# Pairs of experts taken from the two ends of the list of pairs in turn, in a mixture-of-experts layer

**Profiler page.** The page is one execution under the profiler, slowest core; times in us unless marked ns, Lnnn a source line. Parts: engine busy times, 40 slices in busy tenths (PEclk is TensorE's granted clock), DMA queues, the critical chain, the costliest instruction groups (busy, mean ns, idle before and its releaser), DMA issues.

```text
span 1636.6 us, 53929 instructions
## 1 busy us (share of the span) xinstructions
PE 1441.6 (88%) x22298; PEld 911.6 (56%) x22299; DVE 626.5 (38%) x1872; ACT 250.9 (15%) x679; POOL 324.9 (20%) x510
## 2 busy tenths in 40 slices
PE   5998995778886887999999999999999999998985
PEld 2544443555544554666666666666666666654553
DVE  1255698565636421333332233323223323322221
ACT  2222223333311000111000111100111100000000
POOL 1200000000002221223223222322322223222221
PEclk8999996889986898999999999999999999998997
DMA  9654104000035799797979799999999999999993
GB/s 369 210 197 154 52 1 154 1 17 13 1 126 218 293 414 415 271 410 281 411 283 412 282 411 400 402 412 404 403 409 412 409 410 412 412 412 416 411 415 125
DMA packets 88507, 477.14 MB, mean 292 GB/s; under 512 B 10612, under 2 KB 21848, under 8 KB 39256
## 3 DMA queue, kind: packets, MB, share of 16 engines
q1 hardware_dynamic: 72480, 454.49, 67.8%
q0 software_dynamic: 15568, 21.79, 6.2%
q10 hardware_dynamic: 424, 0.43, 0.1%
HBM read 462.11 MB, written 16.65 MB: 293 GB/s over the span
## 4 chain that ended last, share of the span: by engine, by line
PE 56%; DVE 18%; DMA 17%; issue 4%; ACT 4%; SPq 1%; DVEq 0%; POOL 0%; ACTq 0%; POOLq 0%
PE psum L1003 15%; PE psum L981 13%; DMA W<-w_down 13%; PE psum L963 7%; PE psum L734 6%; PE psum L785 4%; DMA W<-w_up 2%; PE psum L989 2%; DVE SMALL L1425 2%; DVE SMALL L1420 2%; ACT SMALL L655 2%; DMA W<-w_in 2%; DVE W L1107 1%; DVE SMALL L1106 1%; DVE SMALL L1423 1%
## 5 line engine op out<-in xcount | busy, mean ns | idle before, releaser
L963 PE MATMUL psum<-W,SMALL 128*32 128x128 f32 x9984 | 339.2, 280 | 10.8 <-DMA W<-w_up 10.8
L1003 PE MATMUL psum<-W,SMALL 128*32 128x256 f32 x4992 | 314.0, 391 | 25.7 <-DMA W<-w_down 19.6
L981 PE MATMUL psum<-W,SMALL 128*32 128x256 f32 x4992 | 288.2, 383 | 27.3 <-issue 24.6
L963 PEld LDWEIGHTS psum<-W,SMALL 128*32 128x32 f32 x9984 | 280.0, 109 | 47.0 <-DMA W<-w_up 13.9
L981 PEld LDWEIGHTS psum<-W,SMALL 128*32 128x32 f32 x4992 | 162.0, 111 | 146.0 <-issue 44.6
L1003 PEld LDWEIGHTS psum<-W,SMALL 128*32 128x32 f32 x4992 | 147.4, 111 | 140.1 <-DMA W<-w_down 26.8
L1420 DVE TENSOR_TENSOR SMALL<-psum,biasT 128x256 f32<-128x256 f32 x78 | 33.1, 424 | 457.2 <-PE psum L989 457.2
L734 PE MATMUL psum<-W 128*128 128x512 f32 (+1 forms) x384 | 158.8, 568 | 2.6 <-DMA W<-w_in 2.6
L469 POOL DMA_INDIRECT acc_scratch<-SMALL,gidx x78 | 124.6, 1597 | 73.2 <-POOL SMALL L466 65.3
L651 ACT ACTIVATE SMALL<-psum 128x256 f32<-128x256 f32 x78 | 30.0, 385 | 673.1 <-PE psum L981 673.1
L454 POOL COPY SMALL<-SMALL 128x256 f32<-128x256 f32 x78 | 31.3, 401 | 443.7 <-PE psum L937 437.9
(11 more groups left out here) (275 smaller groups left out, 1307.0 us busy)
## 6 DMA issues: line engine op xcount, KB each, us to landing
W<-w_up SPq DMA_DIRECT2D x128, 1024.0 KB, 28.1
W<-w_down SPq DMA_DIRECT2D x128, 1024.0 KB, 27.5
W<-w_gate SPq DMA_DIRECT2D x128, 1024.0 KB, 25.4
W<-w_ada SPq DMA_DIRECT2D x12, 2048.0 KB, 13.4
W<-w_in SPq DMA_DIRECT2D x5, 2048.0 KB, 7.9
W<-w_out SPq DMA_DIRECT2D x1, 4096.0 KB, 18.9
W<-x SPq DMA_DIRECT2D x4, 512.0 KB, 15.3
W<-x SPq DMA_DIRECT2D x1, 2048.0 KB, 8.0
```

The lines of the kernel that those rows point to most:

```text
L963: ins = pe.matmul(bank[2 + hf][BS * q:BS * q + BS, 0:P], xT[:, k % 2, k // 2, :], w, start=(k == 0), stop=(k == KT - 1))
L981: ins = pe.matmul(bank[0][BS * q:BS * q + BS, 0:DQ], xT[:, k % 2, k // 2, :], GATE[s][:, k, DQ * q:DQ * q + DQ], start=(k == 0), stop=(k = ...
L1003: ins = pe.matmul(bank[6][BS * q:BS * q + BS, 0:DQ], aT[:, 4 * hf + i, :], DOWN[s][:, k, DQ * q:DQ * q + DQ], start=(k == 0), stop=(k == K ...
```

**Starting point.**

- median of 3 runs: 1632.46 us (1630.5 to 1637.51)
- profiled execution, own time: 1638.4 us
- its span in the profile: 1636.6 us
- TensorE busy: 1441.6 us, 88% of the span
- VectorE, ScalarE, GpSimd busy: 38%, 15%, 20%
- DMA, mean rate over the span: 292 GB/s
- mean granted TensorE clock: 0.937 of full speed
- chain that ended last: TensorE 56%, VectorE 18%, DMA 17%

**Reference program.**

```python
def moe(h, router_w, router_b, w_gate, b_gate, w_up, b_up, w_down, b_down):
    logits = (hf @ router_w + router_b).astype(jnp.float32)
    top_vals, top_idx = lax.top_k(logits, TOP_K)          # 4 of 32
    gates = jax.nn.softmax(top_vals, axis=-1)
    ...                                                    # tokens sorted by expert, in blocks
    def expert_block(args):
        xb, e = args
        g = xb @ w_gate[e] + b_gate[e]                     # each weight is 1024 x 1024, 4 MB
        u = xb @ w_up[e] + b_up[e]
        g = jnp.minimum(g, SWIGLU_LIMIT)
        u = jnp.clip(u, -SWIGLU_LIMIT, SWIGLU_LIMIT)
        a = g * jax.nn.sigmoid(SWIGLU_ALPHA * g) * (u + 1.0)
        return a @ w_down[e] + b_down[e]
    ...                                                    # times the gate, summed for each token
```

**Modification.**

`rankcol` holds for each expert the number of experts (of 2 to 31) with more tokens: 0 is the largest, 29 the smallest. `poscol` becomes its position. Before, pair k (k = 1 to 15, positions 2k and 2k+1) held the k-th smallest and the k-th largest. Now the odd-numbered pairs are filled from the outer end of that list (pair 1 the first, pair 3 the second, pair 5 the third) and the even-numbered ones from the inner end (pair 2 the fifteenth, pair 4 the fourteenth), so that pair 15 is the eighth. The smaller expert of a pair still comes first.

```diff
-            link(ts(lowcol, rankcol, 2.0, 3.0, ALU.mult, ALU.add))
-            link(ts(poscol, rankcol, -2.0, 60.0, ALU.mult, ALU.add))
+            link(ts(lowcol, rankcol, -1.0, 29.0, ALU.mult, ALU.add))
+            link(tt(lowcol, lowcol, rankcol, ALU.min))
+            link(ts(poscol, lowcol, -4.0, 60.0, ALU.mult, ALU.add))
+            link(ts(lowcol, lowcol, 4.0, 2.0, ALU.mult, ALU.add))
             link(tt(poscol, poscol, lowcol, ALU.min))
+            link(ts(lowcol, rankcol, 15.0, None, ALU.is_lt))
+            link(tt(poscol, poscol, lowcol, ALU.add))
             link(ts(poscol, poscol, 2.0, CT[0:NE, C_FIRST:C_FIRST + 1], ALU.max, ALU.min))
```

**Estimate beforehand.** Large pairs were taken as bound by TensorE, the last four by DMA. With the last transfer's end nearly unchanged and more blocks behind it, 1632.5 + 21.5 = 1654 us, range 1643 to 1663.

**After the run.** Run time went up by 1.2%.

| | before | after |
|---|---|---|
| median (4 runs each) | 1634.78 us (1630.5 to 1637.51) | 1652.43 us (1650.36 to 1655.19) |
| ratio | | 1.0117, 95% interval 1.0088 to 1.0146 |
| span of the profiled execution | 1636.6 us | 1650.7 us |
| TensorE busy | 1441.6 us | 1440.1 us |
| DMA moved | 477.14 MB | 477.14 MB |

The change makes the kernel 1.17% slower, 17.7 us by the medians; the two profiled spans are 14.1 us apart. TensorE does the same work and the DMA engines move the same bytes, so the difference is waiting: from 660 us on TensorE waits for weights for 19.0 us in all before and 32.7 us after, 13.7 us more. Further down, one of the ten executions of the kernel with pairs 2 and 15 exchanged took 2069.9 us at a mean granted clock of 0.646, and the ratio leaves it out.

The account below looks back on a forecast made before the run.

Parts of the forecast that it names:

- The idle DMA time: Inside five-block experts of the expert stage: about 13 us idle per large pair stays, as weights have two buffers per matrix.
- Stalls of about 10 us: Mid-stage, where a one-block expert follows a two-and-two pair: new stalls of about 10 us replace the present waits at the end.
- The end of the last transfer: End of the expert stage's weight stream: the last transfer ends within 5 us of its present end, near 1603 us.
- The work behind it: Behind the last transfer: three blocks instead of one, two more, 25.3 us; with transfer-end and clock adjustments, 15 to 28 us.
- the slow 13.4 us of the old last block: Before the change, the one block lying behind 1608 us in the last expert: about 13.4 us long.
- the 21.5 of the sum: Whole kernel: 21.5 us added to 1632.5 us, giving 1654 us.

**Why the prediction was right, and which of its terms were off.**

- **What the change costs.** The kernel took 1652.4 us instead of 1634.8, ratio 1.0117; 1654 was forecast, as 21.5 us more than 1632.5. The main cause is the pair of experts that stands last. Before, both of its experts had two blocks of tokens; with the change they have one and four. So the last expert has four blocks instead of two, and what remains behind the last weight transfer grew from 18.0 us to 40.5 us (from the chain of waits: last transfer's end to last matmul's end). This is shown by two runs. Moving that one pair to the end of the old order, with no alternation, gave 1654.8 us against 1631.2 on the same chip. Keeping the alternation, with a two-and-two pair at the end, gave 1634.0 us against the same 1631.2, the same within the interval (0.9988 to 1.0029). Whether the four blocks of the last expert matter alone, or the five of the last pair, was not separated: the pair was not run with its larger expert first.

- **The idle DMA time is hardly filled.** The prediction held that the idle time of the DMA engines inside five-block experts would stay, because weights have only two buffers. The traces bear this out in the main: in the three pairs of one and five blocks behind 700 us, the missing rate (343 to 344 GB/s against 412 before; 378 to 379 after, over the longer stretches that hold a two-and-two pair as well) comes to 39 us of idle time before and 34 us after. Between 700 and 1600 us the engines carried, by the last column (GB/s) of four stretches after the change, 353 MB in all:

```profile
700.00:950.00 250.00, 229.91 (x4651) 150.68 (x4651) 70.54 (x211) 24.28 (x72) 66.68 (x104) 0.97 0.98 393
950.00:1200.00 250.00, 232.27 (x4688) 151.62 (x4689) 72.02 (x214) 24.29 (x72) 68.45 (x108) 0.98 0.94 375
1200.00:1400.00 200.00, 193.01 (x3974) 127.88 (x3973) 61.30 (x183) 20.63 (x61) 57.50 (x92) 1.00 1.02 409
1400.00:1600.00 200.00, 186.65 (x3777) 121.96 (x3781) 58.52 (x174) 18.99 (x56) 55.30 (x89) 0.98 0.99 395
```

Before, the same stretches had 348, 406, 411 and 412 GB/s, which is 353 MB too. The idle time is mostly spread differently. Each five-block expert has 63 us of work and lets the 31 us of transfers of one other expert in; then the queue waits for a buffer. The longest of its waits is 34.5 us in the 90 us around such an expert after the change, and 36.2 us in the 78 us of such a pair before, both for TensorE's gate stage. A kernel with a third buffer was not tried.

The DMA page of the Trainium skill ("DMA: Bandwidth & Descriptors", Specifications) gives 435 GB/s as the ceiling of the fabric. The saturated stretches here moved 412 to 416 GB/s, which agrees; by that figure a faster stream would gain 5% at most, as an estimate.

- **The stalls move.** Stalls of about 10 us were forecast in the middle, where a one-block expert follows a pair of two and two blocks. The trace has four of them, the next expert's first block taking 23 us instead of 12.7, and each comes at a place where the kernel before ran on. They take the place of the waits at its end: the kernel that kept three of them, with a two-and-two pair last, was as fast as before, and TensorE's waits for weights from 660 us on came to 19.4 us in it against 19.0. After the change itself they came to 32.7 us, and the 13.7 us more are nearly all of the 14.1 us between the spans.

- **The end of the last transfer was mis-sized.** It was forecast within 5 us of 1603 us, and came at 1595.1, 8.3 us earlier. Of this, 1.4 us is an earlier start, seen at the first pair (646.6 against 648.0 us). Another 5 us is the somewhat shorter idle time (39 us before, 34 us after, as above); the remaining 2 us were not traced.

- **The work behind it was mis-sized.** Two more blocks at 12.67 us are 25.3 us; the difference was 22.5. Before, the chain right behind the last transfer had 4.49 us for 40 down matmuls and 4.18 us for a gate stage, after 2.37 and 3.45, which makes up 2.8 us. The cause is the granted clock, and where its low stretch fell. Before, it was 0.66 on the mean from 1603.4 to 1612.2 us, right behind the last landing (1603.4). After, it was 0.56 from 1585.3 to 1591.4 us, ahead of the last landing (1595.1), and 1.00 in the 40.5 us behind it. The forecast took the slow 13.4 us of the old last block over unchanged.

- **Luck in the total.** By the traces the change costs 14.2 us, 7.3 us less than the 21.5 of the sum; by the medians it is 17.7 us. That the time came within 2 us of 1654 is in part luck: the median before was 1634.8 us in four runs, where the sum started from 1632.5, and single executions of one kernel differ by 5 to 10 us. The way the change works was forecast; the total is closer than its terms.

Where the end stands, by the traces, in us. Times are counted from the landing that ends the first pair's wait (648.0, 646.6, 644.0 and 641.6 us), because the stage began at slightly different times; the last column is a sum of waits:

| order | last pair | last landing | last matmul's end | behind the landing | TensorE's waits for weights from 660 us on |
|---|---|---|---|---|---|
| before | 2, 2 | 955.5 | 973.4 | 18.0 | 19.0 |
| alternating (the change) | 1, 4 | 948.6 | 989.0 | 40.5 | 32.7 |
| old order, eighth pair last | 1, 4 | 954.2 | 994.7 | 40.5 | 33.9 |
| alternating, small pair last | 2, 2 | 952.0 | 969.6 | 17.6 | 19.4 |

The landings lie within 7 us in all four orders; the blocks behind them set the rest. And with two thirds of the transfers of weights, and the same matmuls, the old order took 1582.2 us and the alternating one 1583.6 (one run each), so nothing else in the order costs anything near 17 us.

**What to carry to other kernels.**

When a stream of weights is nearly the bound, add up two things for each order: when the last transfer lands, and how much work can start only then. The kernel cannot end before that sum. Here a last expert of two blocks left 18 us behind the last landing and one of four left 40.5 us, so let a small item stand last. Do not count on mixed large and small items to fill idle transfer time: with two buffers a large item let in one expert's transfers in either order, and 34 of 39 us of idle time stayed. Whether deeper buffers would change that was not tried. Stalls that a new order puts in the middle need not cost anything at the end: three of them, each making a block 10 us longer, left the time as it was.

**What the runs showed that was not expected.**

In these traces the granted clock falls for some us at a stall, and it matters on which side of the last landing that stretch lies. Within the 23 us of a stalled block the clock was 0.85 on the mean, and in the block behind it 1.00 again. In the kernel before, TensorE's waits around its last transfer were all for down pieces (5.0 us from 1572 to 1605 us), and the slow stretch came behind them: the gate stage there took 4.18 us instead of 3.45. In the changed kernel it waited first for up pieces (5.5 us) and then for a down piece (1.8 us); the slow stretch lay between the two, where part of it was covered by the transfer that TensorE had to wait for anyway. So the same work behind a landing came out 2.8 us apart.

The stage's start also varied between executions: the wait of the first pair ended between 641.6 and 648.0 us, with the same code ahead of it but for the few column operations. That is over a third of the effect under study, and is why landings are compared from that point.
